# Spreading the accumulation of the later w_ada chunks, with the last chunk's 32 slices moved beside the FFN's first eight passes

**Profile.** How to read it: one execution, slowest core, us unless ns; L and a number is a source line. 1 busy time by engine, 2 the same in 40 slices (tenths; PEclk the granted TensorE clock), 3 DMA queues, 4 the chain that set the end, 5 groups by cost and what they waited for, 6 DMA issues and landing times.

```text
span 1801.9 us, 22810 instructions
## 1 busy us (share of the span) xinstructions
PE 1672.7 (93%) x8614; PEld 1359.7 (75%) x8614; DVE 1103.6 (61%) x1286; ACT 727.2 (40%) x830; POOL 76.8 (4%) x147
## 2 busy tenths in 40 slices
PE   3799998999989679989998969999999999899998
PEld 1456676788877458778886858888888888788886
DVE  3635564577786766876996585555555555455545
ACT  2212225533343122444442365555555554344444
POOL 0000000000001101110010000000000000000000
PEclk9999999999998789999998989999999999999999
DMA  6857746566658758988888745565566556455553
GB/s 226 287 172 262 243 136 197 163 203 192 190 156 288 231 188 272 299 269 262 275 272 289 237 137 188 190 192 188 186 189 192 189 186 189 160 193 192 194 191 128
DMA packets 263713, 378.12 MB, mean 210 GB/s; under 512 B 13685, under 2 KB 222976, under 8 KB 262048
## 3 DMA queue, kind: packets, MB, share of 16 engines
q1 hardware_dynamic: 242784, 296.19, 51.1%
q0 software_dynamic: 20336, 80.36, 13.4%
q10 hardware_dynamic: 528, 0.67, 0.1%
HBM read 372.99 MB, written 4.19 MB: 209 GB/s over the span
## 4 chain that ended last, share of the span: by engine, by line
PE 75%; DVE 10%; DMA 10%; issue 3%; ACT 2%; ACTq 0%; POOL 0%; DVEq 0%; SPq 0%; POOLq 0%
PE ps L1306 27%; PE ps L1307 14%; DMA a2raw<-in_w_ada 9%; PE ps L1314 9%; PE ps L1316 8%; PE ps L1315 8%; DVE acc L977 2%; DVE lo L863 2%; PE ps L1267 2%; PE ps L1257 1%; PE ps L1461 1%; DMA cp<-k_pack 1%; PE ps L1437 1%; PE ps L1388 0%; PE ps L1452 0%
## 5 line engine op out<-in xcount | busy, mean ns | idle before, releaser
L863 DVE TENSOR_TENSOR lo<-raw,hi 128x1024 fp32r<-128x1024 f32 x488 | 593.4, 1221 | 363.8 <-ACT hi L690 299.2
L1306 PE MATMUL ps<-hx,hi 128*128 128x512 f32 x1408 | 489.0, 394 | 2.5 <-DVE lo L863 2.4
L1306 PE MATMUL ps<-hxc,hi 128*128 128x512 f32 x1088 | 411.7, 419 | 46.5 <-DVE lo L863 46.5
L690 ACT ACTIVATE hi<-raw 128x1024 fp32r<-128x1024 f32 x260 | 275.2, 1060 | 330.0 <-PE ps L1307 197.7
L1307 PE MATMUL ps<-hx,lo 128*128 128x256 f32 x1408 | 390.1, 277 | 0.0
L508 ACT ACTIVATE hi<-raw 128x1024 fp32r<-128x1024 f32 x224 | 235.9, 1058 | 321.9 <-PE ps L1307 165.1
L1307 PE MATMUL ps<-hxc,lo 128*128 128x256 f32 x1088 | 313.4, 288 | 0.0
L1306 PEld LDWEIGHTS ps<-hx,hi 128*128 128x128 f32 x1408 | 264.0, 188 | 64.8 <-DVE lo L863 3.4
L1306 PEld LDWEIGHTS ps<-hxc,hi 128*128 128x128 f32 x1088 | 215.2, 198 | 109.8 <-DVE lo L863 43.4
L1307 PEld LDWEIGHTS ps<-hx,lo 128*128 128x128 f32 x1408 | 264.4, 188 | 0.0
L1307 PEld LDWEIGHTS ps<-hxc,lo 128*128 128x128 f32 x1088 | 216.1, 199 | 1.7 <-issue 1.4
(11 more groups left out here) (265 smaller groups left out, 1619.9 us busy)
## 6 DMA issues: line engine op xcount, KB each, us to landing
raw<-in_w_in SPq DMA_DIRECT2D x160, 512.0 KB, 4.9
a2raw<-in_w_ada POOLq DMA_DIRECT2D x128, 512.0 KB, 5.1
raw<-in_ffn_gate SPq DMA_DIRECT2D x88, 512.0 KB, 3.4
raw<-in_ffn_up SPq DMA_DIRECT2D x88, 512.0 KB, 3.5
raw<-in_ffn_down SPq DMA_DIRECT2D x88, 512.0 KB, 3.6
ada_raw<-in_w_ada SPq DMA_DIRECT2D x64, 512.0 KB, 4.7
raw<-in_w_out SPq DMA_DIRECT2D x32, 512.0 KB, 5.2
raw<-in_p_gla SPq DMA_DIRECT2D x16, 512.0 KB, 4.7
```

Of the source, the lines that this page charges most:

```text
L690: nc.scalar.activation(hi[:, slot, :], raw[:, uu % RING, :], ACT.Copy).then_inc(hi_done, 1)
L863: V.tensor_tensor(lo[:, uu % RING, :], raw[:, uu % RING, :], hi[:, uu % 4, :].bitcast(f32), SUB).then_inc(lo_done, 1)
L1306: mm(bank(b), hi[:, uu % 4, c0:c0 + P], feat[:, k, :], start=first, stop=False)
```

**Old kernel.**

- time, median of 3 runs: 1804.81 us (1802.09 to 1806.05)
- profiled execution: its own time / span in the profile: 1803.66 us / 1801.9 us
- TensorE matmul busy: 1672.7 us, 93%
- VectorE busy: 1103.6 us, 61%
- ScalarE busy: 727.2 us, 40%
- mean granted TensorE clock: 0.968
- chain of waits that ended last: TensorE / VectorE / DMA: 75% / 10% / 10%

**Computes.**

```python
sh1, sc1, g1, sh2, sc2, g2 = modulation(c, w_ada, b_ada)   # silu(c) @ w_ada + b_ada, 6 parts of 2048
hx = rmsnorm(x, norm_pre_mix) * (1.0 + sc1) + sh1
x = x + g1 * rmsnorm(mixer(hx, s_f, s_b, ...), norm_post_mix)   # GLA branch, Hyena branch (DFT), merge, w_out
hx = rmsnorm(x, norm_pre_ffn) * (1.0 + sc2) + sh2
x = x + g2 * rmsnorm(swiglu(hx, ffn_gate, ffn_up, ffn_down), norm_post_ffn)   # hidden width 5632
```

**Patch.** The parts are taken in the order sh2, g1, sc2, g2 instead of sh2, sc2, g1, g2. The first 32 slices lie 2.45 units apart (before 1.8), the second 32 lie 1.25 apart from unit 110 (before 0.5 apart from unit 92), the third 32 lie 1.6 apart from unit 162 (before 1.1 from unit 112, and the fourth 1.95 from unit 158). The last 32 are taken four to a pass in the FFN's first eight passes, for which VectorE's loop is unrolled. The first part's sums move from unit 89 to 106; the sums for sc2 are column sums between mixer and FFN, where the row sums of g2 stood; those row sums now lie inside the last FFN pass, after its unit 11, and the product with norm_post_ffn moves to the end. Semaphores follow.

```diff
             STEPS += [("cum", h, 43 + 8 * h, "pad"), ("score", h, 46 + 8 * h, "pd"),
                       ("mix", h, 49 + 8 * h, "pa")]
         STEPS += [("sumsq", 0, 76, "pda"), ("onorm", 0, 78, "d"), ("onorm", 1, 80, "d"),
-                  ("onorm", 2, 82, "d"), ("onorm", 3, 84, "d"), ("uturn", 0, 87, "pa"),
-                  ("red", 0, 89, "pd")]
-        STEPS += [("dft", i, 93 + 5 * i, "pd") for i in range(4)]
-        STEPS += [("red", 1, 110, "pd"), ("idft", 0, 114, "pd"), ("idft", 1, 118, "pd"),
-                  ("cut", 0, 124, "d"), ("cut", 1, 130, "d"), ("red", 2, 150, "pd"),
-                  ("row", 0, 154, "d")]
+                  ("onorm", 2, 82, "d"), ("onorm", 3, 84, "d"), ("uturn", 0, 87, "pa")]
+        STEPS += [("dft", i, 93 + 5 * i, "pd") for i in range(3)]
+        STEPS += [("red", 0, 106, "pd"), ("dft", 3, 108, "pd"), ("idft", 0, 114, "pd"),
+                  ("idft", 1, 118, "pd"), ("cut", 0, 124, "d"), ("cut", 1, 130, "d"),
+                  ("red", 1, 152, "pd"), ("row", 0, 158, "d")]
         PLACE = {(0, 0): 0, (0, 2): 1, (1, 1): 2, (1, 2): 3, (0, 1): 4, (1, 0): 5}
...
-        A2_CHUNK = [3, 4, 2, 5]
-        A2_AT = ([27 + int(1.8 * a) for a in range(32)] + [92 + int(0.5 * a) for a in range(32)]
-                 + [112 + int(1.1 * a) for a in range(32)] + [158 + int(1.95 * a) for a in range(32)])
+        A2_CHUNK = [3, 2, 4, 5]
+        A2_AT = ([27 + int(2.45 * a) for a in range(32)] + [110 + int(1.25 * a) for a in range(32)]
+                 + [162 + int(1.6 * a) for a in range(32)])
         def a2_at(u):
             return [a for a, v in enumerate(A2_AT) if v == u]
...
                                ).then_inc(a2_in[a % 2], 16)
             pool.wait_ge(kv_ev, 12 * NB)
-            for a in range(32):
+            for a in range(25):
                 a2_load(a)
             for e in "pda":
                 pool.wait_ge(x_sem[e], upto(STEPS, e, stepno("onorm", 3)))
...
             pool.dma_start(kk2[:].rearrange("p a b n -> p (a b n)"), kk_dram).then_inc(s_kkl, 16)
             pool.dma_start(inv[:], k_inv.rearrange("k p n -> p k n")).then_inc(s_inv, 16)
-            for a in range(32, 64):
+            for a in range(25, 34):
                 a2_load(a)
             pool.wait_ge(x_sem["d"], upto(STEPS, "d", stepno("dft", 3)))
             pool.dma_start(grow[:], b_ada[:, 2 * D:3 * D].broadcast_to([P, D])).then_inc(s_row[0], 16)
-            for a in range(64, 96):
+            for a in range(34, 64):
                 a2_load(a)
-            pool.wait_ge(x_sem["p"], upto(STEPS, "p", stepno("red", 2)))
+            pool.wait_ge(x_sem["p"], upto(STEPS, "p", stepno("red", 1)))
             pool.dma_start(acc[:], n_post_mix.broadcast_to([P, D])).then_inc(s_row[1], 16)
-
-            for a in range(96, 116):
+            for a in range(64, 87):
                 a2_load(a)
             pool.wait_ge(ev_dve, N_GRP["w"][0])
             pool.dma_start(x1[:], x.rearrange("(t p) n -> p t n", p=P)).then_inc(s_x1, 16)
-
-            for a in range(116, 128):
+            for a in range(87, 96):
                 a2_load(a)
             pool.wait_ge(j_dve, 4)
             pool.dma_start(grow[:], b_ada[:, 5 * D:6 * D].broadcast_to([P, D])).then_inc(s_row[2], 16)
+
+            for a in range(96, 128):
+                a2_load(a)
             pool.wait_ge(j_pe, 1)
             pool.dma_start(acc[:], n_post_ffn.broadcast_to([P, D])).then_inc(s_row[3], 16)
...
                 first_high(uu)
             for j in range(KD):
                 act.wait_ge(n_pe, j + 1)
+                if j == 0:
+                    act.wait_ge(j_mod, 1)
                 if j >= 2:
                     act.wait_ge(n_dve, j - 1)
                 nc.scalar.activation(evt2[:, j % 2, :], bank(4 + j % 4)[:, 0:256], ACT.Identity,
...
                 if r < 2:
                     if a == 0:
                         dve.wait_ge(kv_ev, 12 * NB)
-                    elif 32 <= a < 96:
-                        dve.wait_ge(x_sem["p"], upto(STEPS, "p", stepno("red", a // 32 - 1)))
+                    elif 32 <= a < 64:
+                        dve.wait_ge(x_sem["p"], upto(STEPS, "p", stepno("red", 0)))
+                    elif 64 <= a < 96:
+                        dve.wait_ge(x_sem["d"], upto(STEPS, "d", stepno("row")))
                     elif a >= 96:
-                        dve.wait_ge(x_sem["d"], upto(STEPS, "d", stepno("row")))
+                        dve.wait_ge(j_cols, 1)
                     V.tensor_scalar(dst, src, cs[:, 0, 0:1], None, MUL).then_inc(a2_done, 1)
                 else:
                     dve.wait_ge(a2_done, a - 1)
...
                 elif name == "red" and i == 0:
                     V.tensor_tensor(modc[:, 5, :], bank(0)[:, 0:KD], col1[:, B_SH2:B_SH2 + KD], ADD
                                     ).then_inc(done, 1)
-                elif name == "red" and i == 1:
-                    link(V.tensor_tensor(modc[:, 4, :], bank(0)[:, 0:KD], col1[:, B_SC2:B_SC2 + KD],
-                                         ADD))
-                    V.scalar_tensor_tensor(modc[:, 4, :], modc[:, 4, :], 1.0,
-                                           col1[:, N_FFN:N_FFN + KD], ADD, MUL).then_inc(done, 1)
                 elif name == "red":
                     dve.wait_ge(s_row[0], 16)
                     V.tensor_tensor(grow[:], bank(0, 4), grow[:], ADD).then_inc(done, 1)
...
                 V.scalar_tensor_tensor(x1[:, t, :], yt[:, t, :], st[:, 20 + t:21 + t],
                                        x1[:, t, :], MUL, ADD).then_inc(j_dve, 1)
-            dve.wait_ge(j_pe, 1)
-            dve.wait_ge(s_row[2], 16)
-
-            V.tensor_tensor(grow[:], bank(0, 4), grow[:], ADD).then_inc(f_up, 2)
+            dve.wait_ge(j_cols, 1)
+            link(V.tensor_tensor(modc[:, 4, :], bank(0)[:, 0:KD], col1[:, B_SC2:B_SC2 + KD], ADD))
+            V.scalar_tensor_tensor(modc[:, 4, :], modc[:, 4, :], 1.0, col1[:, N_FFN:N_FFN + KD], ADD,
+                                   MUL).then_inc(j_mod, 1)
             dve.wait_ge(j_act, 4)
             link(V.reciprocal(st[:, 26:28], st[:, 24:26]))
             for k in range(2):
...
                 for t in range(2):
                     ins = V.tensor_scalar(xn[:, t, cols], x1[:, t, cols], st[:, 26 + t:27 + t],
                                           None, MUL)
+                    if t == k == 0:
+                        ins.then_inc(f_dve, 1)
                 ins.then_inc(j_xn, 1)
             for j in range(KD):
                 if j % 4 == 2:
...
                 link(V.tensor_copy(hx2[:, j, 0:256], evt2[:, j % 2, :]))
                 V.tensor_tensor(hx2[:, j, 256:512], evt2[:, j % 2, :],
                                 hx2[:, j, 0:256].bitcast(f32), SUB).then_inc(n_dve, 1)
-            dve.wait_ge(s_row[3], 16)
-            dve.wait_ge(f_up, 2)
-
-            V.tensor_tensor(grow[:], grow[:], acc[:], MUL).then_inc(f_dve, 1)
-
             def low_at(uu, it=None, per=16):
                 dve.wait_ge(hi_done, (uu + 1) if it is None else it * per + (uu + 1))
                 cut_low(uu)
-            with dve.Fori(0, NG // 2) as it:
+            def gate_up(it, j):
+
+                low_at(NM + j, it)
+                if j in (10, 18):
+                    k = (j - 10) // 8
+                    dve.wait_ge(f_act, it * 2 + (k + 1))
+                    V.tensor_tensor(ft[:, 2].rearrange("p (t n) -> p t n", t=2), halves(4 * k, 0),
+                                    ft[:, 0].rearrange("p (t n) -> p t n", t=2), ADD
+                                    ).then_inc(f_add, 1)
+                    V.tensor_tensor(ft[:, 3].rearrange("p (t n) -> p t n", t=2),
+                                    halves(4 * k + 2, 0),
+                                    ft[:, 1].rearrange("p (t n) -> p t n", t=2), ADD
+                                    ).then_inc(f_up, 1)
+                if j in (11, 19):
+                    k = (j - 11) // 8
+                    dve.wait_ge(f_silu, it * 2 + (k + 1))
+                    dve.wait_ge(f_up, it * 2 + (k + 1))
+                    V.tensor_tensor(hf[:, bass.ds(it * 4 + 2 * k, 2), :],
+                                    ft[:, 2].rearrange("p (t n) -> p t n", t=2),
+                                    ft[:, 3].rearrange("p (t n) -> p t n", t=2), MUL
+                                    ).then_inc(f_dve, 1)
+
+            for it in range(8):
                 for j in range(4, 20):
-                    low_at(NM + j, it)
-                    if j in (10, 18):
-                        k = (j - 10) // 8
-                        dve.wait_ge(f_act, it * 2 + (k + 1))
-                        V.tensor_tensor(ft[:, 2].rearrange("p (t n) -> p t n", t=2),
-                                        halves(4 * k, 0),
-                                        ft[:, 0].rearrange("p (t n) -> p t n", t=2), ADD
-                                        ).then_inc(f_add, 1)
-                        V.tensor_tensor(ft[:, 3].rearrange("p (t n) -> p t n", t=2),
```

(66 more changed lines are left out.)

**Effect.** Change in run time: -1.3%.

| | before | after |
|---|---|---|
| time, median | 1803.45 us (4 runs, 1801.62 to 1806.05) | 1780.34 us (4 runs, 1778.99 to 1782.12) |
| profiled execution: own time / span | 1803.66 / 1801.9 us | 1778.99 / 1777.2 us |

The ratio is 0.9871 with a 95% interval of 0.9854 to 0.9889: 23 us less.

The account below looks back on a forecast made before the run. The prediction took TensorE to set the end, busy all 180 of 180 us in the FFN. Its terms, -27 - 4 - 2 + 3.6 + 2, gave about -27 us: 1777 us, range 1765 to 1792 us.

Parts of the forecast that it names:

- The burst: Mixer, 32 slices of w_ada two to a unit: taking it away gives back 27 of TensorE's 30.3 us of waits.
- The wider spacing of the other parts: Mixer: 1.25 instead of 1.1 units between 760 and 820 us gives perhaps 4 us; the first part's spacing maybe 2.
- The p units: 880 to 940 us, VectorE nearly full: slices at 1.6 instead of 1.95 units may cost TensorE 2 us.
- Row sums in the last FFN pass: Moved from the wait between mixer and FFN into a busy FFN pass: cost 3.6 us of TensorE.
- The slices beside the FFN stay hidden: FFN: a slice per four units adds 1.28 us to 11 us in which VectorE works about 6; should stay hidden.
- The rival of the prediction: FFN: every slice delays a low part TensorE awaits, 32 times 1.28, 41 us, about 1818 us; held unlikely, slower 0.04.

**Why the prediction was right in its time and wrong in some of its terms.**

The change made the kernel 23 us faster (1803.45 to 1780.34 us, ratio 0.9871, interval 0.9854 to 0.9889); forecast were 27 us, 1777 us, with a range of 1765 to 1792. That the sum came out so close was luck: misses on both sides nearly cancelled. Stretches are bounded below by low parts: low part n is the one that VectorE makes for unit n, and the time from the start of one to the start of another, from one profiled execution of each kernel, bounds the same work.

**The main cause is that the burst is gone.** Before, 32 slices of w_ada were accumulated two to a unit beside the DFT. VectorE takes its work in program order; it waited 35.5 us for slices between 560 and 700 us (the forecast put these waits between 580 and 660), and TensorE 30.3 us for the low parts behind them. With that part alone left out of the kernel before, the time fell from 1806.9 to 1757.0 us (one run, against a median of 13 that lie between 1798 and 1817). With the burst put back into the changed kernel, the units around it (low parts 84 to 108) took 132.6 us again, as before, instead of 89.3, and the time was 0.55% under the kernel before instead of 1.29%. Another reading, that only the amount of VectorE's work in the mixer counts, falls with that kernel, though not wholly: where no slices were left behind the burst, low parts 108 to 164 took 172.2 us instead of 188.1.

**The burst: forecast 27 of 30 us of waits back, too small.** Low parts 92 to 164 took 60 us less (301.2 to 241.2), and still 44 less if a new stall just ahead of them is counted in (84 to 164: 321.2 to 277.4). The prediction counted waits alone. It had the granted clock of 0.80 between 580 and 660 us in hand and gave it no price. From low part 84 to 164 TensorE's idle time fell by 21 us (39.3 to 18.5). In the same stretch it worked at 1.2 instead of 2.4 GHz for 42.8 us before and 11.8 after. A pair of a unit's matmuls, 512 and 256 columns, took 640 ns at the lower level and about 350 at the full one, so these 31 us are worth about 14 us, an estimate. The Trainium skill's page "TensorE: Matmul & The Clock Gate" (What's actually happening) says that the low rate is the default and that activity releases it. The trace agrees: 0.80 where TensorE was busy 28.0 and 25.7 of 40 us, 1.00 between 880 and 940 us, where it was busy 60 of 60. The stretch with the burst therefore pays twice for a wait.

**The wider spacing of the other parts: forecast 4 and 2 us, neither seen in the time.** Slices 1.25 instead of 1.1 units apart were to give back 4 us. Low parts 108 to 164 took 188.6 us before and 188.1 after; TensorE's idle time there did fall from 9.0 to 5.1 us, but 25 more matmuls, about 4 us, lie in that stretch. The first part's wider spacing was to bring 2 us: low parts 24 to 84 took 0.9 us less (273.2 to 272.3), and 272.1 to 274.2 us in the other kernels with that spacing, so no gain is shown.

**A step that was missing: the slice behind kk, 13 us lost.** In the changed kernel GpSimd issues slices 25 and 26 of the first part only after kk, a load of 2 MB, and waits for the normalisation ahead of kk (28.2 us). VectorE stood 12.45 us at slice 25 and TensorE up to 10.8 us in one wait. With just these two slices issued ahead of kk, low parts 84 to 108 took 75.9 us instead of 89.3, and the kernel 1762.4 us (0.9748 of the kernel before, interval 0.9682 to 0.9814). The prediction read the new spacing and not the new order of the loads.

**The p units: forecast 2 us, measured 7.** The prediction said that slices 1.6 instead of 1.95 units apart, where VectorE was already busy 59.3 of 60 us, may cost TensorE 2 us. The place was right and the size too low: low parts 164 to 200 took 118.7 us instead of 111.4. In three waits TensorE stood 5.5 us for low parts there, which the kernel before did not have. The size is uncertain: five other kernels with the same slices there took 115.0 to 119.8 us. About 1.4 us came back in the w units. With the slices 1.8 units apart that stretch still took 118.7 us, so how the loss divides between VectorE's work and late slices is not settled.

**Row sums in the last FFN pass: right.** The row sums of g2 were to cost their 3.6 us of TensorE in a pass that has no idle time; the stretch around them grew by 3.7 (9.9 to 13.6 us).

**The slices beside the FFN stay hidden: right, but the FFN is 9 us slower all the same.** A slice per four units was to fit into VectorE's free time there. TensorE waits under 1 us for low parts in the FFN, and without any slices beside it low parts 228 to 396 take the same 470.2 us. They took 461.4 before. TensorE is busy throughout and its pairs of matmuls come 353 instead of 347 ns apart, also in the passes that have no slices. Stalls of different lengths put into seven passes of one kernel gave 353 ns behind four and 347 behind three, at full clock. In the changed kernel itself the pairs come 353 ns apart up to the row sums of the last pass and 347 behind them. So the pace changes where the stream of matmuls is interrupted, and lasts until the next interruption. What picks it there is open. It may be the moment of the restart or that at which the clock rises again, since directly behind each of the seven stalls pairs came 640 ns apart, at the lower level. An operation that brought back an early wait of 1.7 us did not bring back 347 ns. Without those stalls, six kernels with the changed FFN code ran nearly all their passes at 353 ns, and two with the old code at 347.

**The rival of the prediction, 41 us more because every slice in the FFN delays a low part, did not come:** the FFN's gate and up matmuls wait 0.9 us in all for anything.

Together, by low parts: -60 in the old burst and behind it, +16 ahead of it, +7 in the p units, -3 in w and the join, +9 by pace, +4 by row sums, +4 at the start (the same code in all kernels, 256.9 to 261.3 us in nine executions), -1 at each of two other places: -25 us in the profiled executions.

**What to carry to other kernels.**

When work on an in-order engine is spread out, redo the order of every queue that feeds it: a wide spacing can push a small load behind a large one that waits for something else. Price an idle TensorE by its waits and by the clock that the profile shows around them; here the waits alone, 30 us, were three fifths of the 50 us that the burst cost. And where a stage is bound by TensorE alone, compare matmuls per us before and after: here they changed by 2% with TensorE's work unchanged and TensorE busy throughout.

**What the runs showed of the hardware that was not expected.**

A stream of weight loads and matmuls of 512 and 256 columns, never waiting and at full clock, ran at either of two paces, 347 or 353 ns a pair, 44.4 or 45.2 us an FFN pass, and kept it over hundreds of us. The Trainium skill's page "TensorE: Matmul & The Clock Gate" (Wait — 56ns, not 53.3ns?) gives, for matmuls back to back, columns over 2.4 GHz and about 2.5 ns more from start to start; an estimate by that page is 325 ns for the pair. Here a weight load stands ahead of every matmul; the trace shows neither pace that short, and the measurement decides.
